# The rwkv stage: products of the two directions paired over the quarters of the array, stream products between the levels, and one exponent in place of two

**Profiler page.** One profiled execution on the slowest core, in us unless ns is written; L12 is line 12 of the kernel. 1 busy time (PEld: TensorE's weight loads), 2 busy tenths in 40 slices (PEclk: granted clock), 3 DMA queues, 4 the chain that ended last, 5 costly groups with the idle time before them and its releaser, 6 DMA issues.

```text
span 3609.1 us, 77243 instructions
## 1 busy us (share of the span) xinstructions
PE 3495.1 (97%) x29038; PEld 3257.5 (90%) x29038; DVE 2396.6 (66%) x3379; ACT 1635.1 (45%) x2234; POOL 352.1 (10%) x401
## 2 busy tenths in 40 slices
PE   8999999999999999889999999999999799999997
PEld 8998889899999999889888888889999788888886
DVE  6977767755665477876656565676666665656566
ACT  6456333344444434644444444443444443434344
POOL 5000323200020000212000000020000300000003
PEclk9999999999999999999999999999999899999998
DMA  6444222245655555445555655555554455555564
GB/s 251 158 158 141 84 84 84 72 163 186 202 183 186 186 169 160 145 154 178 185 190 183 194 183 193 183 190 180 169 162 158 131 192 186 187 186 192 183 195 152
DMA packets 165418, 606.16 MB, mean 168 GB/s; under 512 B 18384, under 2 KB 18512, under 8 KB 164992
## 3 DMA queue, kind: packets, MB, share of 16 engines
q1 hardware_dynamic: 164016, 598.25, 51.0%
q10 hardware_dynamic: 1040, 3.16, 0.2%
q0 software_dynamic: 192, 2.23, 0.2%
HBM read 601.47 MB, written 2.10 MB: 167 GB/s over the span
## 4 chain that ended last, share of the span: by engine, by line
PE 86%; DVE 9%; ACT 3%; issue 2%; POOL 1%; DMA 0%; DVEq 0%; ACTq 0%; POOLq 0%
PE bank L332 26%; PE bank L317 14%; PE bank L318 14%; PE bank L319 14%; PE bank L335 13%; PE bank L1291 4%; DVE w_lo L306 3%; ACT w_hi L297 1%; POOL x_norm_acc L426 0%; DVE xa L1903 0%; ACT X L2716 0%; PE bank L1531 0%; DVE nrm_kk L992 0%; DVE xa L1896 0%; DVE ff_s L2133 0%
## 5 line engine op out<-in xcount | busy, mean ns | idle before, releaser
L297 ACT ACTIVATE w_hi<-raw 128x1024 fp32r<-128x1024 f32 x1130 | 1163.2, 1053 | 888.3 <-PE bank L319 516.5
L306 DVE TENSOR_TENSOR w_lo<-raw,w_hi 128x1024 fp32r<-128x1024 f32 x1130 | 1368.4, 1249 | 99.7 <-ACT w_hi L297 99.3
L332 PE MATMUL bank<-hid,w_hi 128*128 128x512 f32 x2048 | 644.8, 396 | 1.4 <-DVE hid L2146 1.2
L317 PE MATMUL bank<-hx,w_hi 128*128 128x256 f32 x1568 | 460.2, 294 | 12.2 <-DVE w_lo L306 12.2
L335 PEld LDWEIGHTS bank<-hid,w_lo 128*128 128x128 f32 x2048 | 385.3, 188 | 90.1
L318 PE MATMUL bank<-hx,w_hi 128*128 128x256 f32 x1568 | 445.9, 284 | 0.0
L319 PE MATMUL bank<-hx,w_lo 128*128 128x256 f32 x1568 | 445.4, 284 | 0.0
L335 PE MATMUL bank<-hid,w_lo 128*128 128x256 f32 x2048 | 402.5, 278 | 0.0
L317 PE MATMUL bank<-u,w_hi 128*128 128x256 f32 (+1 forms) x1280 | 366.9, 287 | 9.5 <-DVE w_lo L306 9.5
L318 PE MATMUL bank<-u,w_hi 128*128 128x256 f32 (+1 forms) x1280 | 368.8, 288 | 0.0
L319 PE MATMUL bank<-u,w_lo 128*128 128x256 f32 (+1 forms) x1280 | 367.4, 287 | 0.0
(11 more groups left out here) (459 smaller groups left out, 6218.7 us busy)
## 6 DMA issues: line engine op xcount, KB each, us to landing
raw<-stream SPq DMA_DIRECT2D x1130, 512.0 KB, 4.1
x_raw<-xT SPq DMA_DIRECT2D x4, 512.0 KB, 7.3
mem_raw<-memT ACTq DMA_DIRECT2D x4, 512.0 KB, 10.1
x_res<-xT POOLq DMA_DIRECT2D x1, 2048.0 KB, 8.6
out<-X SPq DMA_DIRECT2D x4, 512.0 KB, 2.6
cst<-consts SPq DMA_DIRECT2D x1, 1504.0 KB, 13.1
w_sb<-w ACTq DMA_DIRECT2D x1, 384.0 KB, 5.2
a_sb<-a ACTq DMA_DIRECT2D x1, 384.0 KB, 5.3
```

The costliest lines, as they stand in the source:

```text
L297: nc.scalar.activation(w_hi[:, slot], raw[:, slot], ACT.Copy).then_inc(hi_ready, 1)
L306: nc.vector.tensor_tensor(w_lo[:, slot], raw[:, slot], w_hi[:, slot].bitcast(F), ALU.subtract).then_inc(lo_ready, 1)
L317: nc.tensor.matmul(dst, w_hi[:, slot, j], hi, start=first, stop=False)
L332: nc.tensor.matmul(bank[:], w_hi[:, slot, i], moving[:, kt].rearrange("p a t -> p (a t)"), start=kt == 0, stop=False)
```

**Old kernel.**

| what | before |
|---|---|
| median of 3 runs | 3610.25 us (3609.06 to 3611.95) |
| the profiled execution | 3610.88 us, span 3609.1 us |
| TensorE busy | 3495.1 us (97%) |
| TensorE weight loads | 3257.5 us (90%) |
| VectorE busy | 2396.6 us (66%) |
| ScalarE busy | 1635.1 us (45%) |
| GpSimd busy | 352.1 us (10%) |
| chain that ended last | PE 86%, DVE 9%, ACT 3%, issue 2%, POOL 1% |
| line 1291 (the small products) in that chain | 4% |

**Computes.**

```python
def rwkv7_scan(r, w, k, v, kk, a):
    decay = jnp.exp(-jnp.exp(w))
    b = kk * a
    def step(S, inp):
        r_t, d_t, k_t, v_t, kk_t, b_t = inp
        sa = jnp.einsum('bhij,bhj->bhi', S, -kk_t)
        S = S * d_t[:, :, None, :] + sa[..., None] * b_t[:, :, None, :] + v_t[..., None] * k_t[:, :, None, :]
        return S, jnp.einsum('bhij,bhj->bhi', S, r_t)
    _, y = lax.scan(step, S0, xs)
...
    for d in range(N_DIR):
        if d == 0:
            y_sum = y_sum + rwkv7_scan(r4, wd4, kd4, v4, kk, ad4)
        else:
            y_sum = y_sum + flip(rwkv7_scan(flip(r4), flip(wd4), flip(kd4), flip(v4), flip(kk), flip(ad4)))
```

**Change tried.**

- In the levels, X of the second direction goes through the off-diagonal quarters (cross=1), alternating with T of the first, and T of the second alternates with X of the first. The second direction's u is kept in the other orientation: a further product (u0_1) makes it, VectorE masks it, and GpSimd adds the identity as its last step of the pair. The product katv1 moves up beside katv0. W and SA of the steps change quarters accordingly.
- Two `go` products stand in each of four levels and two before the first step; the portions at the start, in the preparation and between the chunk products shrink (8 to 4, 24 to 22, 3x7 to 3x6; 64 in all).
- The exclusive exponent e2 is the inclusive one e1 read one column over, in a tile with a column of ones; the subtraction sx, the activation e2 and the copy e_end fall away.
- VectorE's splits and gates move to other places in the pair.

```diff
-GO_START, GO_PREP, GO_GRAM, GO_STEP = 8, 24, 7, 1
+GO_START, GO_PREP, GO_GRAM, GO_LEVEL, GO_SOLVED, GO_STEP = 4, 22, 6, 2, 2, 1
...
+            w["e1"], w["e2"] = decay[d][:, :, 1 - d:CH + 1 - d], decay[d][:, :, d:CH + d]
+            w["end"] = decay[d][:, :, CH * (1 - d):CH * (1 - d) + 1]
...
-
-                    rw_o.done(nc.gpsimd.tensor_tensor(w["u"][:], w["mt"][:], level(0), ALU.mult), f"u0_{d}")
-                    need(pool, rw_o, f"u0_{d}", p)
-                    rw_o.done(nc.gpsimd.tensor_tensor(w["u"][:], w["u"][:], ident, ALU.add), f"u1_{d}")
+                    if d == 0:
+                        rw_o.done(nc.gpsimd.tensor_tensor(w["u"][:], w["mt"][:], level(0), ALU.mult), f"u0_{d}")
+                        need(pool, rw_o, f"u0_{d}", p)
+                        rw_o.done(nc.gpsimd.tensor_tensor(w["u"][:], w["u"][:], ident, ALU.add), f"u1_{d}")
                 for l in LV:
                     if l > 1:
                         for d, w in enumerate(dirs):
+                u = dirs[1]["u"]
+                need(pool, rw_v, "u0_1", p)
+                rw_o.done(nc.gpsimd.tensor_tensor(u[:], u[:], ident, ALU.add), "u1_1")
...
-        TILE_2 = (2, 3)
+        TILE_2 = (1, 3)
...
                 for d, w in enumerate(dirs):
-                    need(act, rw_v, f"sx{d}", p)
-                    rw_a.done(nc.scalar.activation(w["e1"][:], w["s"][:], ACT.Exp, scale=-HALF_DECAY), f"e1{d}")
-                    rw_a.done(nc.scalar.activation(w["e2"][:], w["sx"][:], ACT.Exp, scale=-HALF_DECAY), f"e2{d}")
+                    need(act, rw_v, f"s{d}", p)
+                    rw_a.done(nc.scalar.activation(w["e1"], chunks(w["s"][:]), ACT.Exp, scale=-HALF_DECAY), f"e1{d}")
                     rw_a.done(nc.scalar.activation(w["e3"][:], w["s"][:], ACT.Exp, scale=HALF_DECAY), f"e3{d}")
...
+            for d in D2:
+                nc.vector.memset(decay[d][:, :, CH * d:CH * d + 1], 1.0).then_inc(decay_one, 1)
...
-                    need(v, rw_v, f"s{d}", p)
-                    rw_v.done(nc.vector.tensor_tensor(w["sx"][:], w["s"][:], w["th"][:], ALU.subtract), f"sx{d}")
...
-                    rw_v.done(nc.vector.tensor_tensor(w["abd"][:], chunks(kkn[:, p]), chunks(w["e2"][:]), ALU.mult), f"abd{d}")
+                    rw_v.done(nc.vector.tensor_tensor(w["abd"][:], chunks(kkn[:, p]), w["e2"], ALU.mult), f"abd{d}")
                     rw_v.done(nc.vector.tensor_tensor(w["bbd"][:], chunks(w["bb"][:]), chunks(w["e3"][:]), ALU.mult), f"bbd{d}")
-                    end = CH - 1 if d == 0 else 0
-                    rw_v.done(nc.vector.tensor_copy(e_end[d][:], chunks(w["e1"][:])[:, :, end]), f"end{d}")
-                split_lo(v, pair_tile(p, 0).later(), (0,))
-                dve_pair_gate(v, p, 0)
-                split_lo(v, pair_tile(p, 0).later(), (1,))
                 up, first, incl = ([const(n) for n in names] for names in (("head_up", "head_lo"), ("first_lo", "first_up"),
                                                                            ("head_up_incl", "head_lo_incl")))
                 for n, k, dst, mask, sign in (("mt", 0, "mt", up, -1.0), ("kat", 1, "kat", up, 1.0), ("m", 2, "tm", first, -1.0)):
+                    if n == "kat":
+                        dve_pair_gate(v, p, 0)
                     for d, w in enumerate(dirs):
                         need(v, rw_p, f"{n}{d}", p)
                         rw_v.done(nc.vector.scalar_tensor_tensor(w[dst][:], value_part(bank_of(d, k), 0), sign, four(mask[d]), ALU.mult, ALU.mult), f"{n}{d}")
+                split_lo(v, pair_tile(p, 0).later(), (0,))
...
-                need(v, rw_v, "end1", p)
-                rw_v.done(nc.vector.tensor_tensor(ks[:], dirs[0]["kd"][:], dirs[1]["kd"][:], ALU.add), "ks")
+                split_lo(v, pair_tile(p, 0).later(), (1,))
+                ks = dirs[0]["kd"]
+                rw_v.done(nc.vector.tensor_tensor(ks[:], ks[:], dirs[1]["kd"][:], ALU.add), "ks")
...
-                dve_pair_tile(v, p, 1)
+                dve_pair_gate(v, p, 1)
+                split_lo(v, pair_tile(p, 1).later(), (0,))
                 for d, w in enumerate(dirs):
-                    need(v, rw_p, "krtv0" if d == 0 else "katv1", p)
-                    rw_v.done(nc.vector.tensor_scalar(w["nkatv"][:], value_part(bank_of(d, 2 * d), 0), -1.0, None, ALU.mult), f"nkatv{d}")
+                    need(v, rw_p, f"krtv{d}", p)
+                    rw_v.done(nc.vector.tensor_scalar(w["nkatv"][:], value_part(bank_of(d, 0), 0), -1.0, None, ALU.mult), f"nkatv{d}")
...
+                need(v, rw_p, "u0_1", p)
+                rw_v.done(nc.vector.scalar_tensor_tensor(dirs[1]["u"][:], value_part(bank_of(1, 2), 0), -1.0, four(const("first_lo")),
+                                                         ALU.mult, ALU.mult), "u0_1")
+                split_lo(v, pair_tile(p, 1).later(), (1,))
...
-                        if d == 1 and l == TILE_2[0] - 1:
+                        if d == 1 and l == 2:
                             dve_pair_gate(v, p, 2)
                         if d == 1 and l in TILE_2:
                             split_lo(v, pair_tile(p, 2).later(), (TILE_2.index(l),))
...
-                            rw_v.done(nc.vector.tensor_scalar(st[d][:, now], st[d][:, old], e_end[d][:, c:c + 1], None, ALU.mult), f"G{s}_{d}")
+                            rw_v.done(nc.vector.tensor_scalar(st[d][:, now], st[d][:, old], dirs[d]["end"][:, c], None, ALU.mult), f"G{s}_{d}")
...
-                    need(pe, rw_v, f"end{d}", p)
-                    need(pe, rw_o, f"rbd{d}", p)
+                    need(pe, rw_v, f"bbd{d}", p)
                 both(*[(bank_of(d, 0), 0, w["bbd"], w["abd"], d, f"mt{d}") for d, w in enumerate(dirs)])
+                for d in D2:
+                    need(pe, rw_o, f"kbd{d}", p)
...
                 go(GO_GRAM)
                 for d in D2:
                     need(pe, rw_v, f"mt{d}", p)
+                    need(pe, rw_o, f"rbd{d}", p)
                 both(*[(bank_of(d, 0), 0, w["bbd"], w["rbd"], d, f"brt{d}") for d, w in enumerate(dirs)])
...
-                both((bank_of(0, 0), 0, w0["kat"], v_tok[0], 0, "katv0"), (bank_of(1, 0), T, w1["krt"], v_tok[1], 1, "krtv1"))
-                both((bank_of(0, 0), T, w0["krt"], v_tok[0], 0, "krtv0"), (bank_of(1, 1), 0, w1["kbd"], istack, 1, "ktok1"))
-                both((bank_of(0, 1), 0, w0["kbd"], istack, 0, "ktok0"))
+                both(*[(bank_of(d, 0), 0, w["kat"], v_tok[d], d, f"katv{d}") for d, w in enumerate(dirs)])
+                both(*[(bank_of(d, 0), T, w["krt"], v_tok[d], d, f"krtv{d}") for d, w in enumerate(dirs)])
+                both(*[(bank_of(d, 1), 0, w["kbd"], istack, d, f"ktok{d}") for d, w in enumerate(dirs)])
 
                 need(pe, rw_a, "btok1", p)
-                both((bank_of(1, 2), 0, w1["kat"], v_tok[1], 0, "katv1"))
+                both((bank_of(1, 2), 0, w1["bbd"], w1["abd"], 0, "u0_1"))
                 go(GO_GRAM)
...
-                    rw_p.done(each(bank_of(d, 1), w["ml"][l], w["tm"]), f"X{l}_{d}")
+                    return bank_of(d, 1), 0, w["ml"][l], w["tm"], d, f"X{l}_{d}"
...
                         need(pe, rw_o, f"u1_{d}", p)
                         need(pe, rw_a, f"btok{d}", p)
-                        need(pe, rw_v, f"krtv{d}", p)
+                        need(pe, rw_v, "u0_1", p)
...
                 def level_t(l, d):
-                    w = dirs[d]
-                    rw_p.done(each(bank_of(d, 0), w["u"], w["x"]), f"T{l}_{d}")
+                    level_known(l, d)
+                    return bank_of(d, 0), 0, dirs[d]["u"], dirs[d]["x"], d, f"T{l}_{d}"
 
                 def level_u(l, d):
-                    w = dirs[d]
-                    rw_p.done(each(bank_of(d, 2), w["x"], w["u"]), f"U{l}_{d}")
+                    level_known(l, d)
+                    return bank_of(d, 2), 0, dirs[d]["x"], dirs[d]["u"], 0, f"U{l}_{d}"
+
                 for l in LV:
-                    level_x(l, 0)
-                    if l > 1:
-                        level_u(l - 1, 1)
-                    level_x(l, 1)
-                    level_known(l, 0)
+                    if l == 1:
+                        both(level_x(l, 0))
+                    else:
+                        both(level_x(l, 0), level_t(l - 1, 1))
+                        both(level_u(l - 1, 1))
+                    go(GO_LEVEL if l < LEVELS - 1 else 0)
                     if l < LEVELS - 1:
-                        level_t(l, 0)
-                    level_u(l, 0)
-                    level_known(l, 1)
-                    if l < LEVELS - 1:
-                        level_t(l, 1)
+                        both(level_t(l, 0), level_x(l, 1))
                     else:
-                        level_u(l, 1)
+                        both(level_x(l, 1))
+                    both(level_u(l, 0))
+                both(level_u(LEVELS - 1, 1))
+                go(GO_SOLVED)
...
```

(47 more changed lines are left out.)

**Outcome.** The kernel now needs 0.52% more time.

| | before | after |
|---|---|---|
| median | 3610.03 us (4 runs, 3609.06 to 3611.95) | 3628.38 us (4 runs, 3628.09 to 3628.73) |
| ratio | | 1.0052, 95% interval 1.0040 to 1.0064 |
| span of the profiled execution | 3609.1 us | 3626.8 us |

What follows compares the result with a forecast made beforehand. It took TensorE, nearly always busy in the rwkv stage, to set the pace. Terms -3.6 - 0.4 + 1.0 + 0.5 - 0.2 + 1.3 = -1.4 us a pair, -8 us in all: 3602 us, range 3591 to 3611 us.

Steps and rivals of the forecast that it cites:

- the size of that wait: In the levels, TensorE waits for GpSimd's identity of the second direction's u: about 1.3 us a pair.
- TensorE's arrival: TensorE reaches the second direction's first T some 14.7 us after the chunk products began.
- GpSimd's start: GpSimd starts its operations of a pair, after m, about 3.1 us after the chunk products began.
- Its end: GpSimd finishes u's identity, last of fifteen operations, 12.7 us after its start, near 16 us after the chunk products began.
- its likeliest case: For the whole kernel: -1.4 us a pair with a GpSimd wait of 1.3 us, 3602 us; faster had 0.53.
- the gain of the levels: In the levels: -3.6 us for pairing, -0.4 and +0.5 for additions, +1.0 for portion openings, each a pair of heads.
- paired products: In the levels, 8 pairs and 12 single products take 10.2 us for 13.8: -3.6 us a pair of heads.
- the openings of five portions of stream products: Five more portions each open with a product of 0.32 + 0.12 + 0.12 us in place of 0.36: +1.0 us.
- T's addition: In the levels, T's addition and the handovers slightly outlast the single product that follows: +0.5 us a pair.
- the last addition: Two stream products now cover VectorE's last addition, 0.43 us: -0.4 us a pair.
- The preparation: VectorE's chain there loses sx and the copy but gets a shorter cover; wait was 5.9 us over six pairs: -0.2 a pair.
- The slow case: GpSimd held up by q and VectorE late in moved splits cost 4 us a pair: about 3618 us; slower had 0.12.

**Why the prediction was wrong.**

It forecast 3602 us, a gain of 8 us, from a sum of -1.4 us a pair of heads; measured were 3628.4 us, a loss of 18 us or 3.1 us a pair. In the traces a pair, in the mean of the second to the fifth, took 53.3 us before and 56.8 us after, and 52.7 us with the late GpSimd step of the change put early. So that step's lateness cost 4.1 us where the forecast had 1.3, and all the rest of the change gained 0.6 us where the forecast had 2.7.

**The main cause of the outcome is the place of one GpSimd step.** The change makes the identity of the second direction's u GpSimd's last step of a pair, behind the masks of all levels, while TensorE needs it for the second level. TensorE stood still for it 20.6 us, 3.4 us in each of six pairs, and worked at the lower clock behind it. With that step alone moved ahead of the last four masks, the changed kernel took 3607.4 us, 0.9995 of the kernel before (0.9985 to 1.0005); with that step alone made late in the kernel before, it took 3625.5 us, 1.0044 (1.0027 to 1.0061).

**The step that failed: the size of that wait.** The prediction named it and gave it 1.3 us a pair; it measured 3.47 us. TensorE's arrival was right: forecast 14.7 us after the first product of the chunks began, measured 14.85 us (498.22 to 513.07). GpSimd's start was right, 2.9 us for 3.1. Its end was not: forecast near 16 us, measured 17.95 us (516.17), and 0.36 us more passed before TensorE went on. The prediction took fifteen operations at the kernel before's mean of 0.85 us; by that the masks of the levels from the second on would have started 8.2 us in. They started 9.75 us in, when VectorE had done q, the product that GpSimd's masks wait for; GpSimd stood still for it for only 0.36 us, since two of its own operations had taken 1.72 us in place of 0.73 beside VectorE's moved splits. By these rows either alone would have held the masks to nearly that moment. The last nine operations took 8.2 us for 7.65. That q could hold GpSimd up the prediction said, but left it out of its likeliest case; that the splits would slow GpSimd it did not say.

**A cost that it did not have: the clock.** After the wait of 3.47 us, 3.43 us of work ran at a granted clock of 0.52; the same stretch had 0.50 to 0.74 in each of the six pairs. With TensorE given constant products to work on in the wait, the clock stayed at 1.00 and a pair took 55.4 us in place of 56.8, though GpSimd came as late as before: 1.4 us a pair, and up to 1.7 with the 0.3 us by which those products ran over. The Trainium skill, "TensorE: Matmul & The Clock Gate", section "Part 1: The HAM clock gate", says that the array's clock is set by how busy the engine has lately been, at 1.2 GHz after idling and 2.4 GHz after work. The trace agrees, with 0.52 behind the idle stretch and 1.00 ahead of it. In the kernel before with the same step made late, waits of 2.2 us brought the lower clock in two pairs of five.

**The second step that failed: the gain of the levels was there as busy time and mostly not as time.** The forecast was -3.6 us for paired products, +1.0 for the openings of five portions of stream products, and +0.1 for waits (+0.5 for T's addition, -0.4 for the last addition). With the identity early, TensorE's busy time did fall, by 1.9 us a pair in the mean (51.9 to 50.0 us), where -2.6 was forecast; a portion's opening took 0.32 + 0.12 + 0.12 us as forecast. But TensorE's idle time rose by 1.3 us a pair, and the pair took 52.7 us, as against 53.3 before. The waits for the copy of X and the additions of T and U made 2.3 us a pair, 0.4 before. In the kernel before, one direction's products filled the time in which the other's copy and additions ran: its levels passed 11.82 us without a wait. Issued together, both directions ask at nearly the same moment, with one single product of 0.5 us to cover a copy that takes 0.39 us and two handovers; the longest of the waits, 0.7 us, also has one of VectorE's moved splits ahead of it. How much is due to each was not separated. With the pairs issued one product after the other, TensorE's busy time was 1.0 us higher, the idle time 1.2 us lower, and the pair as long, 52.6 us: so what the alternating saves of TensorE's time did not shorten the pair.

**What held.** The order of the costs held: the prediction named GpSimd as what gives back most. The preparation gained more than forecast: its wait fell from 5.9 to 1.4 us over six pairs, 0.75 us a pair for a forecast of 0.2. The slow case that the prediction named, GpSimd held up by q and VectorE late in its moved splits at a cost of 4 us a pair and 3618 us in all, is near what happened: GpSimd's lateness cost 4.1 us a pair. That the two figures agree is in part luck, since the wait itself was 3.5 us and the clock behind it, which the prediction did not have, adds 1.4 us or more, while the waits for x, u and tm were smaller beside it (7.9 us in all, where 13.9 us remain with the step early). The 10 us beyond 3618 us come from the gain elsewhere, 0.6 us a pair for 2.7.

What stays open is the first pair's length, which differs by up to 4 us between kernels with the preparation's wait and the clock behind it, how the new waits of the levels divide between the pairing and the moved splits, and what the use of four quarters is worth by itself.

**What to carry to other kernels.**

When a step is moved to the end of a slow engine's list, work out its end from what it now waits for and from what now runs beside it, not from the old mean, and take the time at which the fast engine asks for it: a forecast of 1.3 us was 3.4 us here. An idle stretch of TensorE can cost more than its length: here 3.4 us of waiting and some 1.5 us of slow work behind it. Two chains that alternate on one engine cover each other's waits; with the two brought into step, and VectorE's work moved with them, the busy time fell (by 1.9 us a pair) and most of it came back as idle time (1.3 us).

**What the runs showed of the hardware that was not expected.**

- The same wait did not always bring the lower clock. In the kernel before with GpSimd's identity step put last, TensorE stood still for 2.2 us in five pairs: behind two of these waits the mean granted clock was 0.66 and 0.60 for 3.4 us (and 0.84 and 0.90 in the 3.4 us after that), behind the other three 1.00. Behind the waits of 3.3 to 3.5 us of the changed kernel it was 0.50 to 0.74 in all six pairs.
- Products of 64x64 in different quarters overlap without being alternated: three issued in turn began 0.29 and 0.30 us apart, where on the same quarters they begin 0.47 us apart.
- An operation of GpSimd on 128x256 values took 0.73 us beside operations of VectorE that read from the accumulator and 1.72 us when it began during VectorE's split of 128x1024. A split that began first took 1.22 us; one that began during an operation of GpSimd took 1.65 us, and that operation kept its 0.74 us.
